# A transformer block in float32 on one core: two tiles of the output projection placed inside the last HGRN unit, the gate folded into the output weights, and norms written in two operations

### Which function is being tuned?

```python
h = layer_norm(x) * (1 + sc1) + sh1
hq, hf, hi, hg, aq, ak, av = split(h @ w_in + b_in)      # T = 1024 tokens, D = 1024
o_rec = hgrn2(hq, hf, hi, hg)                            # 4 heads of 128, gated linear recurrence
o_att = windowed_attention(aq, ak, av)                   # 8 heads of 64
mix = concatenate([o_rec, o_att]) @ w_out                # 1024 x 1024
x = layer_norm(ALPHA * x + gt1 * mix, ln1_g, ln1_b)
h = layer_norm(x) * (1 + sc2) + sh2
ffn = experts(h)                                         # 32 experts, top 2 in one of 4 groups, sorted by expert
x = layer_norm(ALPHA * x + gt2 * ffn, ln2_g, ln2_b)
```

### What was edited?

`EARLY = 2` tiles of the output projection are placed between the steps of the last unit (`EARLY_AT`, matmuls by step), in banks 0 and 1, where the gate projections were; ScalarE copies them into `x2`. GpSimd multiplies `w_out` in place by the gate `gt1` (eight operations of 128x1024), so the projection comes out gated and the residual takes one VectorE operation. Both norms use `gained_norm`: (x - mean) * gain, then times rstd plus bias. `gt1`, `g1`, `b1` and the first rows of x are loaded earlier, and ScalarE's evacuations and TensorE's transposes and router products stand in another order. The core of the diff:

```diff
-        gt1 = part(D)
-        g1, b1 = part(D), part(D)
-        xr, rbuf, h2T = [part(D)], [], []
-        xr.append(part(D))
-        rbuf.extend((part(D), part(D)))
-        h2T.extend((part(D), part(D)))
-        sc2, sh2 = part(D), part(D)
+        b1, xr0, sc2, sh2, xr1, gt1, g1, h2T0, rbuf0, rbuf1, h2T1 = (part(D) for _ in range(11))
+        xr, rbuf, h2T = [xr0, xr1], [rbuf0, rbuf1], [h2T0, h2T1]
...
             sp.wait_ge(z_done, Z_ALL)
             load_gate_up(0, slice(0, 1))
-            sp.wait_ge(mix_done, NT)
+            sp.wait_ge(mix_done, NT - EARLY)
...
+            pool.wait_ge(rows_in, 16 * 7)
+            arrived(pool, "wo0")
+            for i, s in enumerate((0, 3)):
+                if i:
+                    pool.wait_ge(piece_in[3], 16 * 8)
+                for m in range(4):
+                    w = slot(s)[:, m * D:(m + 1) * D]
+                    nc.gpsimd.tensor_tensor(w, w, gt1, ALU.mult).then_inc(wo_scaled, 1)
...
+            def take_early(t):
+                for half in range(2):
+                    act.wait_ge(early_done, 2 * t + half + 1)
+                    nc.scalar.activation(x2[:, t, half * HALF:(half + 1) * HALF], bank(half), ACT.Copy).then_inc(early_out, 1)
+
+            act.dma_start(gt1, gates_d[0:1, :].broadcast_to([P, D])).then_inc(rows_in, 16)
+            act.dma_start(g1, ln1_g.broadcast_to([P, D])).then_inc(norm_in, 16)
...
                         exp_level(u, 0)
+                        if period == UNITS:
+                            act.dma_start(b1, ln1_b.broadcast_to([P, D])).then_inc(norm_in, 16)
+                            act.dma_start(xr[0], x[0, 0:P, :]).then_inc(xr_in[0], 16)
...
-                        for lv in (4, 5):
-                            exp_level(u, lv)
+                        exp_level(u, 4)
+                        if period == UNITS:
+                            take_early(0)
+                        exp_level(u, 5)
                     else:
                         act.wait_ge(ho_done, u + 1)
                         nc.scalar.activation(sq, bank(6), ACT.Square).then_inc(sq_ready, 1)
+                        if period == UNITS:
+                            take_early(1)
...
             act.wait_ge(rows_out, 16 * 2)
-            for dst, src in ((gt1, gates_d[0:1, :]), (g1, ln1_g), (b1, ln1_b), (sh2, rows_d[0:1, :]), (sc2, rows_d[1:2, :])):
-                act.dma_start(dst, src.broadcast_to([P, D])).then_inc(r_in, 16)
-            for t in range(2):
-                act.dma_start(xr[t], x[0, t * P:(t + 1) * P, :]).then_inc(xr_in[t], 16)
+            act.dma_start(xr[1], x[0, P:2 * P, :]).then_inc(xr_in[1], 16)
+            for dst, src in ((sh2, rows_d[0:1, :]), (sc2, rows_d[1:2, :])):
+                act.dma_start(dst, src.broadcast_to([P, D])).then_inc(mod_in, 16)
...
+            for t in range(NT):
+                if t >= 2:
+                    evac_norm(t - 2)
+                if t == NT - 1:
+                    evac_norm(t - 1)
+                root(0)
+                root(1)
+                act.wait_ge(n2_ready, t + 1)
+                act.dma_start(n2_d[t * P * Q4:(t + 1) * P * Q4, :].rearrange("(p q) c -> p (q c)", q=Q4), rbuf[t % 2]).then_inc(n2_out[t % 2], 16)
+                if t + 2 < NT:
+                    act.dma_start(xr[t % 2], x[0, (t + 2) * P:(t + 3) * P, :]).then_inc(xr_in[t % 2], 16)
+            evac_norm(NT - 1)
...
+            def gained_norm(src, between, dst, s, gain, bias):
+
+                V.bn_stats(stats[:, s, 0:6], src[:, 0:512])
+                link(V.bn_stats(stats[:, s, 6:12], src[:, 512:1024]))
+                V.bn_aggr(mv[:, s, :], stats[:, s, :]).then_inc(var_ready, 1)
                 n_norm[0] += 1
                 dve.wait_ge(var_ready, n_norm[0])
-                link(V.scalar_tensor_tensor(r, src, mv[:, 1, 0:1], sc2, ALU.subtract, ALU.mult))
+                link(V.scalar_tensor_tensor(between, src, mv[:, s, 0:1], gain, ALU.subtract, ALU.mult))
                 dve.wait_ge(rstd_ready, n_norm[0])
-                V.scalar_tensor_tensor(r, r, rstd[:, 1, :], sh2, ALU.mult, ALU.add).then_inc(n2_ready, 1)
+                return V.scalar_tensor_tensor(dst, between, rstd[:, s, :], bias, ALU.mult, ALU.add)
...
-            dve.wait_ge(r_in, 16 * 9)
+            dve.wait_ge(norm_in, 16 * 2)
             for t in range(NT):
-                dve.wait_ge(mix_done, t + 1)
-                dve.wait_ge(xr_in[t % 2], 16 * (t // 2 + 1))
+                if t < EARLY:
+                    dve.wait_ge(early_out, 2 * t + 2)
+                else:
+                    dve.wait_ge(mix_done, t - EARLY + 1)
+                dve.wait_ge(xr_in[t % 2], 16 * (t // 2 + 2))
                 if t >= 2:
                     dve.wait_ge(n2_out[t % 2], 16 * (t // 2))
                     dve.wait_ge(t2_done, t - 1)
                 r = rbuf[t % 2]
-                V.tensor_tensor(r, bank(2 * (t % 2), 2), gt1, ALU.mult).then_inc(mix_read, 1)
+                V.scalar_tensor_tensor(r, xr[t % 2], ALPHA, x2[:, t, :] if t < EARLY else bank(2 * (t % 2), 2), ALU.mult, ALU.add).then_inc(mix_read, 1)
                 dve.wait_ge(mix_read, t + 1)
-                link(V.scalar_tensor_tensor(r, xr[t % 2], ALPHA, r, ALU.mult, ALU.add))
-                normalise(r, x2[:, t, :], 0)
-                link(V.tensor_tensor(x2[:, t, :], x2[:, t, :], g1, ALU.mult))
-                link(V.tensor_tensor(x2[:, t, :], x2[:, t, :], b1, ALU.add))
-                modulated_norm(t)
+                link(gained_norm(r, r, x2[:, t, :], 0, g1, b1))
+                if t == 0:
+                    dve.wait_ge(mod_in, 16 * 2)
+                gained_norm(x2[:, t, :], r, r, 1, sc2, sh2).then_inc(n2_ready, 1)
...
+            wo = [slot(s).rearrange("p (m n) -> p m n", m=4) for s in (0, 3)]
+            EARLY_M = (0, 1, 2, 4, 5, 6, 7)
+            EARLY_AT = (3, 3, 3, 3, 2, 2, 0, 3, 3, 3, 3, 4)
+            early_steps = iter([(t, half, m) for t in range(EARLY) for half, m in
+                                [(0, m) for m in EARLY_M] + [(1, m) for m in EARLY_M] + [(0, 3), (1, 3)]])
+
+            def mix_step(t, half, m):
+                if m == EARLY_M[0] and t:
+                    pe.wait_ge(early_out, 2 * (t - 1) + half + 1)
+                if m == 4:
+                    pe.wait_ge(wo_scaled, 8)
+                if m == 3:
+                    pe.wait_ge(head_out, UNITS - 1)
+                step = M(bank(half), lhsT=mixT[:, m, t * P:(t + 1) * P], rhs=wo[m // 4][:, m % 4, half * HALF:(half + 1) * HALF],
+                         start=(m == EARLY_M[0]), stop=(m == 3))
+                if m == 3:
+                    step.then_inc(early_done, 1)
...
                     z = Z0 + 3 * period + part3
+                    if period == UNITS and part3 == 0:
+                        pe.wait_ge(wo_scaled, 4)
+                        z_free(Z_ALL)
+                        z_free(Z_ALL + 1)
...
+                            for _ in range(EARLY_AT[step]):
+                                t, half, m = next(early_steps)
+                                mix_step(t, half, m)
...
-            pe.wait_ge(head_out, UNITS)
-            pe.wait_ge(o_evac, 16)
-            arrived(pe, "wo0")
-            pe.wait_ge(piece_in[3], 16 * 8)
-            wo = [slot(s).rearrange("p (m n) -> p m n", m=4) for s in (0, 3)]
...
+            pe.wait_ge(early_out, 2 * EARLY)
+            for t in range(EARLY, NT):
+                if t >= EARLY + 2:
                     pe.wait_ge(mix_read, t - 1)
+                if t == NT // 2:
+                    pe.wait_ge(head_out, UNITS)
                 for half in range(2):
                     for m in range(8):
                         last = M(bank(2 * (t % 2) + half), lhsT=mixT[:, m, t * P:(t + 1) * P],
                                  rhs=wo[m // 4][:, m % 4, half * HALF:(half + 1) * HALF], start=(m == 0), stop=(m == 7))
-                    if half == 0 and t >= 2:
-                        route(t - 2)
+                    if half == 0:
+                        if t == 4:
+                            route(0)
+                            transpose_norm(1)
+                        if t == 6:
+                            route(3)
+                            transpose_norm(4)
+                        if t == 7:
+                            route(5)
                 last.then_inc(mix_done, 1)
```

More of the change, by code:

```diff
@@ L41 @@
 SETS = 4
+EARLY = 2
 MAX_BLOCKS = 2 * T // BLK + NE
@@ L255, in block_kernel @@
         mix_done, mix_read, xr_in, r_in, n2_ready, n2_out, t2_done, t2_evac, rt_done, rt_read = (
-            sem("mix_done"), sem("mix_read"), [sem("xr_in0"), sem("xr_in1")], sem("r_in"), sem("n2_ready"),
+            sem("mix_done"), sem("mix_read"), x_in[0:2], sem("r_in"), sem("n2_ready"),
             [sem("n2_out0"), sem("n2_out1")], sem("t2_done"), sem("t2_evac"), sem("rt_done"), sem("rt_read"))
         pads_ready, rows_out = sem("pads_ready"), sem("rows_out")
+        early_done, early_out = sem("early_done"), sem("early_out")
```

(31 more changed lines are left out.)

### Where does the old version spend its time?

One profiled execution on the slowest core, in us unless ns is written; L12 is line 12 of the kernel. 1 busy time (PEld: TensorE's weight loads), 2 busy tenths in 40 slices (PEclk: granted clock), 3 DMA queues, 4 the chain that ended last, 5 costly groups with the idle time before them and its releaser, 6 DMA issues.

```text
span 1430.7 us, 35792 instructions
## 1 busy us (share of the span) xinstructions
PE 1182.0 (83%) x15274; PEld 784.1 (55%) x15275; DVE 636.1 (44%) x1555; ACT 234.4 (16%) x467; POOL 134.7 (9%) x207
## 2 busy tenths in 40 slices
PE   5899999989999998799964888877765887687643
PEld 2435455535655555545544777766654776475421
DVE  4656466615556666368884222222220222122137
ACT  1200032223344444111210000000000000000012
POOL 0000100000000000000001111111110111011044
PEclk9998999989999998599977999999996999699777
DMA  9856500030000005223269699999999999999983
GB/s 323 316 185 235 210 25 1 1 118 0 1 1 1 0 1 177 72 90 108 88 265 404 249 368 369 349 336 339 349 354 364 357 342 353 360 362 356 362 308 126
DMA packets 101321, 308.47 MB, mean 216 GB/s; under 512 B 9035, under 2 KB 20459, under 8 KB 101149
## 3 DMA queue, kind: packets, MB, share of 16 engines
q1 hardware_dynamic: 74224, 255.86, 47.7%
q10 hardware_dynamic: 19292, 26.83, 5.3%
q0 software_dynamic: 7760, 25.18, 4.7%
HBM read 279.53 MB, written 28.33 MB: 215 GB/s over the span
## 4 chain that ended last, share of the span: by engine, by line
PE 48%; DMA 37%; DVE 9%; ACT 2%; issue 2%; SPq 1%; ACTq 1%; POOL 0%; DVEq 0%; POOLq 0%
DMA ring<-in_w 16%; PE ps L1309 14%; DMA area<-in_w 10%; PE ps L1516 8%; DMA hx<-in_w 8%; PE ps L1441 4%; PE ps L1557 3%; PE ps L1385 3%; PE ps L1568 2%; PE ps L1336 2%; PE ps L1275 2%; PE ps L1362 1%; PE ps L1444 1%; PE ps L1419 1%; SPq L358 1%
## 5 line engine op out<-in xcount | busy, mean ns | idle before, releaser
L1309 PE MATMUL ps<-hx,ring 128*128 128x512 f32 x544 | 261.4, 620 | 5.0 <-DVE hx L839 4.2
L1557 PE MATMUL ps<-ring,keep 128*32 128x128 f32 x5248 | 163.9, 285 | 26.5 <-DMA ring<-in_w 18.0
L1557 PEld LDWEIGHTS ps<-ring,keep 128*32 128x32 f32 x5248 | 154.4, 115 | 38.2 <-DMA ring<-in_w 20.5
L1309 PEld LDWEIGHTS ps<-hx,ring 128*128 128x128 f32 x544 | 100.9, 197 | 108.5 <-issue 107.6
L1184 DVE TENSOR_TENSOR area<-ps,area 128x256 f32<-128x256 f32 x78 | 33.1, 425 | 238.4 <-DMA y_d<-area 159.5
L1568 PE MATMUL ps<-ring,area 128*32 128x256 f32 x1312 | 85.7, 404 | 54.2 <-DVE area L1179 38.5
L1177 DVE TENSOR_TENSOR ones<-mean,ps 128x64 f32<-128x64 f32 x156 | 31.4, 201 | 219.4 <-PE ps L1557 184.7
L1516 PE MATMUL ps<-ring 128*128 128x512 f32 x256 | 115.6, 607 | 2.9 <-DVE ring L952 2.9
L1568 PE MATMUL ps<-area 128*32 128x256 f32 x1184 | 76.7, 399 | 46.9 <-DVE area L1179 35.5
L702 ACT ACTIVATE mean<-ps 128x128 f32<-128x128 f32 x78 | 21.6, 277 | 572.2 <-PE ps L1557 341.9
L1568 PEld LDWEIGHTS ps<-ring,area 128*32 128x32 f32 x1312 | 48.0, 115 | 82.5 <-issue 69.3
(11 more groups left out here) (264 smaller groups left out, 1375.9 us busy)
## 6 DMA issues: line engine op xcount, KB each, us to landing
ring<-in_w SPq DMA_DIRECT2D x48, 2048.0 KB, 14.0
area<-in_w SPq DMA_DIRECT2D x32, 2048.0 KB, 16.9
hx<-in_w SPq DMA_DIRECT2D x16, 2048.0 KB, 19.4
ring<-in_ada_w SPq DMA_DIRECT2D x12, 2048.0 KB, 9.9
ring<-in_w_in SPq DMA_DIRECT2D x5, 2048.0 KB, 9.1
y_d<-area ACTq DMA_DIRECT2D x78, 128.0 KB
y_d<-area POOLq DMA_DIRECT2D x8, 512.0 KB, 12.9
area<-in_x ACTq DMA_DIRECT2D x8, 512.0 KB, 4.2
```

The costliest lines, as they stand in the source:

```text
L1309: last = M(bank(z % 2), lhsT=stationary[:, k], rhs=hT[:, k, half * HALF:(half + 1) * HALF], start=(k == 0), stop=(k == KD - 1))
L1557: last = M(o[g * BLK:(g + 1) * BLK, 0:P], lhsT=xT[:, k * BLK:(k + 1) * BLK], rhs=W[:, k, g * P:(g + 1) * P], start=(k == 0), stop=(k == KD ...
```

### What were the times without the change?

| | kernel before |
|---|---|
| median of 3 runs | 1433.48 us (1429.88 to 1434.01) |
| the profiled execution's own time | 1432.55 us |
| its span in the profile | 1430.7 us |
| mean granted TensorE clock | 0.918 |
| PE busy | 1182.0 us (83%) |
| PEld (weight loads) busy | 784.1 us (55%) |
| DVE (VectorE) busy | 636.1 us (44%) |
| ACT (ScalarE) busy | 234.4 us (16%) |
| POOL (GpSimd) busy | 134.7 us (9%) |
| chain of waits, by engine | PE 48%, DMA 37%, DVE 9% |
| HBM traffic | 279.53 MB read, 28.33 MB written |

### What was expected?

The prediction took TensorE to set the pace of the projection, with everything behind moving along. Its terms, -28.9 + 5 + 2 - 2.4 = -24.3 us, gave 1409 us, range 1401 to 1419.

### Faster or slower?

The edit saved 0.83% of the run time.

| | before | changed kernel |
|---|---|---|
| median | 1433.36 us (9 runs, 1429.88 to 1436.97) | 1421.46 us (9 runs, 1416.54 to 1427.48) |
| ratio | | 0.9917, 95% interval 0.9902 to 0.9932 |
| the profiled execution's own time | 1432.55 us | 1418.20 us |
| its span in the profile | 1430.7 us | 1416.2 us |
| mean granted TensorE clock | 0.918 | 0.935 |

The change saves 11.9 us by the medians; 24 were forecast, and 1421.46 lies 2.5 us above the range.

The account below looks back on a forecast made before the run.

Parts of the forecast that it names:

- Where the gain comes from: Projection tiles behind the last unit: TensorE sets the pace, so taking out two of eight saves 14.5 us each, 28.9 together.
- VectorE's saving counts once: Projection tiles: two large VectorE operations fewer per tile, 2.4 us, counting only behind the last tile while TensorE sets the pace.
- All behind the tiles moves along: Weight requests and experts after the projection: expected to move one to one with the projection's end.
- GpSimd's multiplications end near the first use, so they cost nothing: Eight weight multiplications, 2484 ns each: half done early, the other four, 10 us, ending near first use; no cost in the sum.
- The last unit takes about 46 us, with the clock 48: Last unit with 32 inserted matmuls: about 46 us instead of 41.6, 5 lost, plus 2 allowed for a late clock.
- The strongest way to slower: Fuller last unit: TensorE at half clock while waiting for GpSimd, gain gone, about 1438 us; slower overall given 0.03.

### Why the prediction missed by half

The forecast was 1409 us, 24.3 below the kernel before; measured are 1421.5, 11.9 below (14.5 in the profiled execution, whose trace the terms below come from). The largest part of the miss is a cost put at nothing: four of GpSimd's multiplications made the period ahead of the last unit 5.5 us longer. The unit cost 2.3 us more than forecast and the tiles gave 2.1 less; what is left elsewhere comes to -0.1, and all of it to the 9.8 us between -24.3 and -14.5.

**Where the gain comes from: right.** The argument was that TensorE paces the stretch of tiles, so two tiles taken out of it shorten it. It went from 129.2 to 102.4 us. With no tile moved, and the gate, the norms and the early loads as in the change, the kernel took 1436.3 us, slower than before (ratio 1.0029, interval 1.0018 to 1.0040): the moved tiles are the main cause of the gain. With one tile moved and the rest as in that kernel it took 1417.7 us. Of the rest only 1.1 us in the tiles and 2.1 us behind them were gained. The term was put at -28.9 and measured -26.8; 3.2 us of idle time of TensorE appear in the stretch, which had none. In a second profiled execution the last tile also ran at a lower clock behind such a wait, and the stretch took 105.7 us.

**VectorE's saving counts once: right.** The argument was that a shorter VectorE helps only behind the last tile, as TensorE sets the pace before. Forecast were -2.4 us behind the last tile; the stretch from the end of the tiles to the first expert matmul fell from 46.6 to 44.5 us, and with no tile moved VectorE had 13.5 us less to do over eight tiles and they took only 1.1 us less.

**All behind the tiles moves along: right.** From the first expert matmul to the end it took 655.8 us before and 656.5 after.

**GpSimd's multiplications end near the first use, so they cost nothing: wrong.** This step asked only when they end, and not what they do to VectorE while they run. They ended in time (557.5 us, with the first use behind 568.6), but in the last period with gate projections they held up three VectorE products on the way to TensorE's next group, 0.42 us each, for as long as a GpSimd operation lasts, 2.24 to 2.56 us. The last 20.0 us of that period became 25.5: 4.0 us of TensorE waiting for two of these products, and 1.5 us of the same matmuls at a lower clock (0.96 for 1.00). The four operations added alone to the kernel before cost 5.9 us (1439.9 against 1433.9); with them moved to VectorE, into its idle time, the changed kernel fell from 1421.7 to 1415.5 us and the stretch was back at 20.02. The Trainium skill, SBUF — State Buffer, sections SBUF: two separate sides and Who interferes with whom, has the rule: a VectorE operation with two SBUF inputs and a GpSimd operation that reads SBUF lock each other out for a whole instruction. By that rule, the trace agrees: the products of two SBUF tiles wait out one operation of 2.45 us and end 0.2 to 0.3 us behind it, and the state updates with one tensor in PSUM keep 0.35 us each.

**The last unit takes about 46 us, with the clock 48: too small, it takes 51.** The step took a period with gate projections (33.4 us), added 7 for eight more matmuls and 5 for the wait. These terms add up to 45.4 and a loss of 3.8 us, which it rounded up to 46 and 5; it compared them with 41.6 us before, and this last unit holds something that such a period does not: the unit's own head product, square and mean, which otherwise run in the next period. From the last inserted matmul to the first late tile they take 4.3 us (608.5 to 612.9). The wait for the gates cost 3.6, and the first three inserted matmuls (six records of the trace) ran at about half clock, 5.1 us for 2.6. Sum: 33.4 + 7 + 3.6 + 4.3 + 2.5 = 50.8 us, measured 51.1. The strongest way to slower, TensorE at half clock all through the fuller unit, did not come: over the unit's last 44.3 us the clock was 0.95.

**What this hides: there is room for one tile, not for two.** In the kernel before TensorE was busy 27.5 of 41.8 us in the last unit at a clock of 0.58. With one tile in it the clock is 0.94, the unit's own matmuls are busy 14.7 us where they took 26.6 with no tile (at 0.60), and it takes 37.1 us, 4.7 less than with none. With two it takes 51.1, with TensorE busy 42.6 of the last 44.3 us. So the first tile saves 15.4 us over unit and tiles together, and the second between -0.9 and 1.1. The kernel with one also had TensorE's and ScalarE's old order behind the unit, so the figure for the second tile holds that difference too. The kernel with one took 1417.7 us (ratio to before 0.9900, interval 0.9878 to 0.9922), no slower than with two (0.9917, 0.9902 to 0.9932). The forecast took the two tiles for worth the same each and did not see that the unit has room for one. The Trainium skill, TensorE: Matmul & The Clock Gate, section What's actually happening, puts it as a state in which the clock is held low by default and "activity releases the throttle". By that, the trace agrees: 0.58 with the gaps, 0.94 to 0.95 with them filled by inserted matmuls.

Left open: whether two tiles with the old order of TensorE and ScalarE, or one tile with VectorE gating the weights, is the better kernel, and what decides whether the last tile falls to the lower clock. None of these was tried.

### What carries over to other kernels?

Work moved into idle time is hidden only as long as the engine has idle time there, and a first portion can more than pay for itself where it keeps TensorE's clock up; count the idle time at the full clock, portion by portion, and do not forget the ends that a steady period hides. An operation given to GpSimd is not free because it ends in time: look at what VectorE does with two SBUF inputs in the same stretch, and whether that is on the way to TensorE. When one engine's order is changed for another's, undo both or neither.

### What did the runs show of the hardware?

A GpSimd operation of 2.45 us on SBUF data made a 0.42 us VectorE product of two SBUF tiles last up to 2.56 us. Four such operations in a row, 9.8 us of GpSimd work, caught three products and cost the kernel 5.9 us. A wait of TensorE of 1.8 us ahead of the last tile left the granted clock at 1.00 over 702 to 715 us in one execution; behind the same wait another had 0.80 over 702 to 719 us and took 3.3 us longer from the first late tile to the end of the last. In the kernel with VectorE gating half of the weights, a wait of 1.8 us at the same place was followed by 0.73 over 702 to 714.5 us.
